# Another place in the order for the last step of the rotation (first block's heads)

**Profiler page.** One profiled execution on the slowest core, in us unless ns is written; L12 is line 12 of the kernel. 1 busy time (PEld: TensorE's weight loads), 2 busy tenths in 40 slices (PEclk: granted clock), 3 DMA queues, 4 the chain that ended last, 5 costly groups with the idle time before them and its releaser, 6 DMA issues.

```text
span 3691.1 us, 47154 instructions
## 1 busy us (share of the span) xinstructions
PE 3588.7 (97%) x17983; PEld 2684.4 (73%) x17983; DVE 1723.2 (47%) x2504; ACT 1388.0 (38%) x2048; POOL 2.4 (0%) x9
## 2 busy tenths in 40 slices
PE   8999999999999999999999899999999999999998
PEld 5565788777775656887777764488888885369997
DVE  5664434433456654344334545543323355543344
ACT  4554323322245543233222334533322334443333
POOL 0000000000000000000000000000000000000000
PEclk9999999999999999999999999999999999999999
DMA  3111233555531112335555210022222222023332
GB/s 112 46 46 40 72 97 99 150 154 147 144 85 46 52 40 69 95 110 150 150 170 154 80 59 3 2 57 63 63 63 63 63 79 64 3 57 92 91 92 79
DMA packets 571918, 304.69 MB, mean 83 GB/s; under 512 B 26544, under 2 KB 565504, under 8 KB 571776
## 3 DMA queue, kind: packets, MB, share of 16 engines
q1 hardware_dynamic: 571120, 302.41, 28.8%
q10 hardware_dynamic: 656, 0.33, 0.0%
HBM read 299.55 MB, written 2.10 MB: 82 GB/s over the span
## 4 chain that ended last, share of the span: by engine, by line
PE 93%; ACT 2%; DVE 2%; issue 1%; DMA 0%; SPq 0%; DVEq 0%; ACTq 0%
PE ps L1067 14%; PE ps L1068 14%; PE ps L1069 14%; PE ps L1386 10%; PE ps L1388 10%; PE ps L1390 10%; PE ps L1579 2%; PE ps L1561 2%; PE ps L1236 2%; PE ps L1267 2%; PE ps L1151 1%; PE ps L1248 1%; PE ps L1520 1%; PE ps L1220 1%; PE ps L1264 1%
## 5 line engine op out<-in xcount | busy, mean ns | idle before, releaser
L1711 ACT ACTIVATE whi<-wraw 128x1024 fp32r<-128x1024 f32 x448 | 470.6, 1052 | 545.5 <-DMA wraw<-in_w_mlp 247.0
L1067 PE MATMUL ps<-uhi,whi 128*128 128x512 f32 (+1 forms) x1456 | 627.1, 431 | 11.9 <-DVE wlo L2309 4.8
L2309 DVE TENSOR_TENSOR wlo<-wraw,whi 128x1024 fp32r<-128x1024 f32 x448 | 546.1, 1220 | 116.7 <-ACT whi L1711 112.2
L1068 PE MATMUL ps<-ulo,whi 128*128 128x512 f32 (+1 forms) x1456 | 573.3, 394 | 0.0
L1069 PE MATMUL ps<-uhi,wlo 128*128 128x512 f32 (+1 forms) x1456 | 573.0, 394 | 0.0
L1067 PEld LDWEIGHTS ps<-uhi,whi 128*128 128x128 f32 x1456 | 274.7, 189 | 136.1 <-issue 71.3
L1068 PEld LDWEIGHTS ps<-ulo,whi 128*128 128x128 f32 x1456 | 275.2, 189 | 77.8 <-issue 23.1
L1069 PEld LDWEIGHTS ps<-uhi,wlo 128*128 128x128 f32 x1456 | 274.4, 188 | 65.4
L1386 PE MATMUL ps<-u2hi,whi 128*128 128x512 f32 (+1 forms) x1216 | 295.5, 320 | 2.8 <-DVE wlo L2309 2.4
L1386 PE MATMUL ps<-yhi,whi 128*128 128x512 f32 (+1 forms) x960 | 293.2, 356 | 0.0
L1388 PE MATMUL ps<-u2lo,whi 128*128 128x512 f32 (+1 forms) x1216 | 293.2, 318 | 0.0
(11 more groups left out here) (313 smaller groups left out, 4629.9 us busy)
## 6 DMA issues: line engine op xcount, KB each, us to landing
wraw<-in_w_in SPq DMA_DIRECT2D x128, 512.0 KB, 3.7
wraw<-in_w_mlp SPq DMA_DIRECT2D x128, 512.0 KB, 4.0
mod_raw<-in_w_mod SPq DMA_DIRECT2D x96, 512.0 KB, 5.3
wraw<-in_w_mlp_in SPq DMA_DIRECT2D x64, 512.0 KB, 4.3
wraw<-in_w_mlp_out SPq DMA_DIRECT2D x64, 512.0 KB, 3.9
wraw<-in_w_branch SPq DMA_DIRECT2D x16, 512.0 KB, 3.5
wraw<-in_w_out SPq DMA_DIRECT2D x16, 512.0 KB, 3.8
wraw<-in_w_o SPq DMA_DIRECT2D x16, 512.0 KB, 3.8
```

Of the source, the lines that this page charges most:

```text
L1067: pe.matmul(bank, whs[:, i], x_hi[:, k], start=(i == 0), stop=False)
L1068: pe.matmul(bank, whs[:, i], x_lo[:, k], start=False, stop=False)
L1711: act.activation(whi[:, r], wraw[:, r], ACT.Copy).then_inc(w_hi, 1)
L2309: dve.tensor_tensor(wlo[:, r], wraw[:, r], whi[:, r].bitcast(F32), ALU.subtract).then_inc(w_split, 1)
```

**Old kernel.**

| what | value |
|---|---|
| time, median of 3 runs | 3690.58 us (3690.3 to 3691.93) |
| the profiled execution | 3693.08 us, span 3691.1 us, granted clock 0.993 |
| TensorE matmul busy | 3588.7 us (97%) |
| VectorE busy | 1723.2 us (47%) |
| ScalarE busy | 1388.0 us (38%) |
| chain that ended last | TensorE 93%, ScalarE 2%, VectorE 2%, issue 1% |
| 150 to 300 us (heads of the first layer) | TensorE 144.60 us, VectorE 97.11 us, ScalarE 81.39 us of 150 |
| 1050 to 1200 us (heads of the second layer) | TensorE 142.72 us, VectorE 94.55 us, ScalarE 82.60 us of 150 |

**Computes.**

```python
proj = jnp.einsum('bsd,dc->bsc', u, w_in[l])
(dq, dk, dv, rq, rk, rv, rg, gq, gk, gv, gate_logits) = split_cols(proj, IN_SPLITS)
dq = partial_rope(rms_norm(dq.reshape(B, S, DIFF_HEADS, 2, DIFF_HEAD_DIM), diff_q_norm[l]))
dk = partial_rope(rms_norm(dk.reshape(B, S, DIFF_HEADS, 2, DIFF_HEAD_DIM), diff_k_norm[l]))
a = differential_attention(dq, dk, dv, lam)
...
rq = apply_rope(rq.reshape(B, S, RET_HEADS, RET_KEY_DIM), rope_ret).astype(f32)
r = bidirectional_retention(rq, rk, rv, log_fwd, log_bwd)
...
gq = axial_rope(rms_norm(gq.reshape(B, S, GQA_KV_HEADS, GQA_GROUP, GQA_HEAD_DIM), gqa_q_norm[l]))
c = grouped_query_attention(gq, gk, gv).reshape(B, S, GQA_WIDTH)
```

**Patch.** The step "roped" stood 0.4 places behind its "rotate". It now gets the first place at or behind that one which lies 1.9 behind the start of a unit (weights stand at 1.7, low parts at 1.8). A step at or ahead of place 18, or behind the 32 units, keeps its place. The function that finds such places is moved up in the file, unchanged.

```diff
+    def between_units(at, place):
+
+        n = max(0, math.ceil((at - place - UNIT_START) / UNIT_SPACE))
+        return UNIT_START + UNIT_SPACE * n + place if n < 32 and at > UNIT_START else at
+
     def rope(dst, slot, table, hd=None, gain=None):
         return Step("rope", dst=dst, slot=slot, table=table, hd=hd, gain=gain)
 
@@ -116,7 +121,7 @@
             put(at + 0.9, "head_scale", rope=r)
             at += 2
         put(at, "rotate", rope=r)
-        put(at + 0.4, "roped", rope=r)
+        put(between_units(at + 0.4, 1.9), "roped", rope=r)
```

More of the change, by code:

```diff
@@ L195, in head_schedule @@
         finish(at + 6.5, att, "ret", h)
-    def between_units(at, place):
-        n = max(0, math.ceil((at - place - UNIT_START) / UNIT_SPACE))
-        return UNIT_START + UNIT_SPACE * n + place if n < 32 and at > UNIT_START else at
     for n in range(len(ends)):
```

**Outcome.** Slower: a run takes 0.61% more time than it did.

The change made the kernel slower: 3712.22 us (median of 5 runs, 3706.18 to 3716.78) against 3690.3 us (5 runs, 3686.97 to 3691.93), a ratio of 1.0061 with a 95% interval of 1.005 to 1.0071. That is 21.9 us more. The prediction was 3694 us, with a range from 3684 to 3702.

A forecast was written before the change was run, and what follows sets the result against it. The prediction took TensorE to bound the kernel and summed -2 + 3.4 + 0.5 - 0.2 = 1.7 us a layer, 3.4 us for two layers: 3690.6 + 3.4 = 3694 us, 8 times in 10 within 3684 to 3702.

The forecast's parts named there:

- TensorE bounds, and its waits for VectorE are what counts: First block's heads: TensorE runs one fixed order, VectorE has spare time, so only places where TensorE finds VectorE results late count.
- Two keys late for their first score: Third and fourth differential heads: keys ready at 191.4 and 224.9 against scores at 189.20 and 223.65, waits of 2.2 and 1.2 us.
- Delay of the next peak: Elsewhere in a layer's heads, the moved step delays the next peak, adding some 0.5 us a layer.
- Gain of 2 us a layer: Removing cases where the step waits for its rotation between a peak and its weights, put at 2 us a layer.
- The case that was named: At 147.45 the step waited 0.65 us for its rotation, between a peak and its weights, holding the weights back to 148.90.
- The forecast of a loss at most of the moved steps: Next peak, softmax and turn delayed some 0.5 us at most of fifteen steps: 15 us, about 3705; slower by over 0.2%: 0.21.
- the 0.2 us that were to fall into old waits: Part of the gains and delays falls where TensorE waited anyway, taken off the sum as 0.2 us a layer.

**Why the prediction was wrong.**

The kernel became 21.9 us slower (3690.3 to 3712.2 us) where 3.4 us were forecast. The main cause: the rotation's last step on VectorE, now behind a unit's weights and the low part of a weight chunk, delivers its key late and frees its PSUM bank late, and TensorE, which takes its matmuls in order, stands still for both. Matmul by matmul, its starts moved by 8.75 us a layer in all, of which late keys are 3.3 and late banks 4.0. Four of the moved steps in each layer, those of the query and key of the third and fourth differential head, carry most of this. With those four put back alone the kernel took 3697.4 us; with those four moved alone, and the rest as before, 3706.2 us against 3690.3.

- **TensorE bounds, and its waits for VectorE are what counts: right, but for the clock (below).** VectorE's busy time did not change (1723.2 and 1723.3 us), and 17.5 of the 21.9 us are later starts of TensorE behind VectorE, with the same matmuls paired one by one in both kernels.
- **Two keys late for their first score, 2.2 and 1.2 us a layer, 3.4 in all: right.** The shifts were 2.09 and 1.21 us, 3.3 in all. The working was sound: the end of the low part, plus the step's 2.1 us, against the start of the score.
- **The step that failed: the sum priced the moved step by the keys that it delivers and the peaks that it delays, and by nothing that it holds.** Its second product also reads the rotated head out of one of two banks of PSUM (called AUX in the kernel), which norm sums and rotations share. A step that runs later frees its bank later. In each layer the key's norm sum waited 2.09 us (third differential head) and 0.91 us (fourth), and a retention head's norm sum 0.97 us: 4.0 us a layer, 8 in two layers, that the prediction did not have. With the step moved for the queries of those two heads alone, which brings the first two of these waits and no others, the kernel took 3697.9 us against 3689.9: 6.0 of these 8.0 us are the waits.
- **Delay of the next peak (the maximum of a score map, ahead of its softmax), 0.5 us a layer: too small.** Two peaks that found the moved step ahead of them made the turns of their weights late by 1.13 and 0.78 us, and one rotation started 0.71 us late, as the scaling of its normed head now stood behind the moved step: 2.6 us a layer.
- **Gain of 2 us a layer, from turns that no longer wait behind the step: too large.** Three turns came 1.1 us earlier in all. The case that was named, a step that waited 0.65 us for its rotation ahead of its unit's weights, did vanish and gave 0.55 us; the same step then stood in front of the next peak and cost 1.13.
- **The clock had no place in the sum.** Behind the late keys the granted clock fell from 2.4 to 1.2 GHz in the profile after, at some 1.6 us a time. Waits explain 17.5 of the 21.9 us; most of the rest goes with the lower clock (0.992 to 0.995 over the runs, against 0.994 to 0.995 in 16 of 17 runs of the kernel before).
- **The forecast of a loss at most of the moved steps** (3705 us, named as the strongest way to a slower kernel) came near in time by luck, and not in kind: thirteen steps a layer move, not some fifteen, and putting back four of them removed 14.8 of the 21.9 us.

Per layer the sum should have been -1.1 + 3.3 + 2.6 + 4.0 = 8.8 us where 1.7 was written. Of the 7.1 us between the two, the bank is 4.0, the delayed peaks 2.1 and the smaller gain 0.9; the 0.2 us that were to fall into old waits are not told apart here.

The Trainium skill, in "TensorE: Matmul & The Clock Gate", section "Step-by-step: what each phase is for", says that matmuls stay in program order and that only weight loads are pulled ahead. By that rule one matmul that waits holds all later ones, and the trace agrees: the turn behind the late norm sum had its softmax weights done at 173.69 us (172.94 + 0.75), but it started at 177.24, behind the norm sum of 176.30.

**What to carry to other kernels.**

Before a step is moved later, list all that it releases, banks and buffers as well as results, and find on the bounding engine the next instruction that needs each of them. Here the place ahead of the low weight part, in place of behind it, gave back 7.7 of the 21.9 us, since keys and banks both came 1.14 us sooner. That edit also moved two steps a layer that had stood exactly on the rounding formula's place, and one of them cost 1.3 us a layer: after a change to such a formula, list which steps it moves. A rule that moves every step of a kind to the next fixed place treats a key that is due at once like one that has time; with the steps that were due at once put back, two thirds of the loss went.

**What the runs showed of the hardware.**

TensorE's clock fell behind single pauses of about 2 us in a stretch that was otherwise busy. In the kernel after, the scores behind the late key and the matmuls that followed ran at the lower level for a while (start, duration):

```profile
192.90 1.79 PE L1236 MATMUL ps<-kb,qb 64*128 64x512 f32 x4 [2.02 <-DVE kb L2461]
...
196.07 0.63 PE L1067 MATMUL ps<-uhi,whi 128*128 128x512 f32 x1
...
196.80 0.39 PE L1069 MATMUL ps<-uhi,wlo 128*128 128x512 f32 x1
```

One matmul of 512 columns took 0.63 us at the lower level and 0.39 at the upper one; the fall cost some 1.6 us of shift in all. It did not follow every such pause. With the step moved for two keys alone (of the third and fourth differential head) it came behind the 2.0 us wait for the key in both layers; with the step moved for the queries and keys of those two heads, behind the 1.9 us wait for the bank and not behind the key; with the queries alone the same wait of 1.9 us was followed by none in the profiled execution. The kernel before has a wait of 1.84 us for ScalarE late in each layer's heads, and the clock fell behind both; in the changed kernel with those two keys put back, it fell behind neither. Shorter pauses were followed by a fall too: with the moved step ahead of the low part, the clock fell in both layers behind two pauses of 1.1 and 1.15 us with one turn of 0.66 us between them. So the times did not follow the waits alone: with the two keys put back the changed kernel ran 8.1 us above the kernel before, though its span multiplied by its mean granted clock, which counts time at the lower clock at its share, was 13.0 us above. What decides whether a pause is followed by a fall stays open. Where times differ by a few tenths of a per cent, that product stood closer to the waits here (within 2.1 us in all seven kernels) than the times did (within 5.4).

The Trainium skill, in "Perfetto Trace Analysis", section "Matmul Optimizations", says that the engine scales its power with its use and that matmuls should run back to back. The traces agree: where the clock fell in the heads, it fell behind pauses, here of 1.1 to 2.1 us.
